# Gate logits by seven products for eight, with the sums of operands on VectorE and GpSimd

### Which function is being tuned?

```python
proj = x @ w_in                      # q k v z | u v_g z_g | q_c z_c | g_logit, 3 x 2048 wide
y_a = moba_attention(q, k, v) * silu(z)
y_g = spatial_gating(u, v_g) * silu(z_g)
y_c = memory_attention(q_c, mem_k, mem_v) * silu(z_c)
gates = sigmoid(g_logit)             # three gates for each of 2048 channels
merged = (gates[0] * (y_a @ w_branch_attn) + gates[1] * (y_g @ w_branch_sgu)
          + gates[2] * (y_c @ w_branch_mem))
x = layer_norm(DN_ALPHA * x + merged @ w_out)
```

### Which lines change?

The gate logits of two blocks of channels (index f) and two halves of rows make a 2 x 2 product with K cut in two. The change forms it from seven block products of 8 steps (56 matmuls of 128x512 where 64 stood), in 24 units (8 pairs of blocks, 3 branches). Five sums of blocks of x are made by VectorE once, two of them in place. For each unit GpSimd loads two weight tiles, makes five sums of weight blocks of 1,024 elements a partition (four instructions), and after them goes on to the next unit's loads. The seven products go through PSUM banks 4 to 7; ScalarE copies two partial results out and VectorE adds them in. Branch products follow in each unit through banks 0 to 3. w_out is cast from DRAM to DRAM during attention, and loaded from there by SyncE's queue from the end of the stage on; the output projection takes the first four row tiles quarter by quarter.

```diff
+    wo_d = nc.dram_tensor("wo_scr", [4, 128, 16, 512], BF16).ap()
...
+        x11, x12, x21, x22 = xT[:, 0:8, 0:512], xT[:, 8:16, 0:512], xT[:, 0:8, 512:1024], xT[:, 8:16, 512:1024]
+        xsum = [P(8 * i, 4096).rearrange("p (k t) -> p k t", k=8) for i in range(3)]
+        gate = [[P(24 + 4 * f + 2 * half, 512, F32) for half in range(2)] for f in range(2)]
+        acc = [[P(32 + 4 * f + 2 * half, 512, F32) for half in range(2)] for f in range(2)]
+        t_one, t_two, t_ten = P(40, 512, F32), P(42, 512, F32), P(58, 512, F32)
+        t_mul = [rden[:], otmp[:]]
+        gw = [P(kb, 7168).rearrange("p (m k n) -> p m k n", m=7, k=8) for kb in (44, 60)]
+        wbr_sb = [P(kb, 2048).rearrange("p (f k n) -> p f k n", f=2, k=8) for kb in (76, 80)]
+        wbr_0 = R_MG[:, 8192:10240].rearrange("p (f k n) -> p f k n", f=2, k=8)
+        wbr_at = lambda n: wbr_sb[n % 2] if n else wbr_0
...
+        wo_at = [[P(44, 7168), R_XT[:, 0:7168], R_XT[:, 8192:15360], P(60, 7168)][q].rearrange("p (k n) -> p k n", n=512) for q in range(4)]
+        wo_end = [[P(74, 1024), R_XT[:, 7168:8192], R_XT[:, 15360:16384], P(58, 1024)][q].rearrange("p (k n) -> p k n", n=512) for q in range(4)]
+        wo_kc = lambda q, kc: wo_end[q][:, kc - 14, :] if kc >= 14 else wo_at[q][:, kc, :]
+        rr = [R_Y[:, i * 4096:(i + 1) * 4096].bitcast(F32) for i in range(6)] + [P(16, 2048, F32), P(24, 2048, F32)]
+        lng_b, lnb_b = P(0, 2048, F32), P(8, 2048, F32)
...
+                if 2 <= hd < 6:
+                    h.dma_start(out=wo_d[hd - 2], in_=wo[hd - 2]).then_inc(st_wo[hd - 2].handle, st_wo[hd - 2].up(by=16))
+
+            def load_gw(n):
+                pr, br = divmod(n, 3)
+                if n >= 2:
+                    e.wait_ge(pe_g, n - 2, 6)
+                for f in range(2):
+                    if n == 1:
+                        e.wait_ge(pe_proj, "qc", 6 + f, 1)
+                    s = l_gw[n % 2][f]
+                    h.dma_start(out=gw[n % 2][:, 2 * f:2 * f + 2, :, :].rearrange("p m k n -> p (m k) n"), in_=wA[72 + br * 16 + 2 * pr + f]).then_inc(s.handle, s.up(n, by=16))
+
+            def sum_w(n):
+
+                w = gw[n % 2]
+                e.wait_ge(l_gw[n % 2][0], n)
+                e.wait_ge(l_gw[n % 2][1], n)
+                if n == 1:
+                    e.wait_ge(pe_proj, "zc", 7, 1)
+                h.tensor_tensor(out=w[:, 4], in0=w[:, 0], in1=w[:, 3], op=ALU.add).then_inc(pool_ws.handle, pool_ws.up(n, 0))
+                h.tensor_tensor(out=w[:, 5:7], in0=w[:, 0:2], in1=w[:, 2:4], op=ALU.add).then_inc(pool_ws.handle, pool_ws.up(n, 1))
+                e.wait_ge(pool_ws, n, 1)
+                h.tensor_tensor(out=w[:, 1], in0=w[:, 1], in1=w[:, 0], op=ALU.subtract).then_inc(pool_ws.handle, pool_ws.up(n, 2))
+                h.tensor_tensor(out=w[:, 2], in0=w[:, 2], in1=w[:, 3], op=ALU.subtract).then_inc(pool_ws.handle, pool_ws.up(n, 3))
+
+            def load_wbr(n):
+                pr, br = divmod(n, 3)
+                if n in (1, 2):
+                    e.wait_ge(pe_mem, "pv", 3, 1, 1)
+                elif n >= 3:
+                    e.wait_ge(pe_br, n - 2, 3)
+                for f in range(2):
+                    s = l_wbr[n % 2][f]
+                    h.dma_start(out=wbr_at(n)[:, f], in_=wbr[br, 2 * pr + f]).then_inc(s.handle, s.up(n, by=16))
 
             for c in range(4):
                 stream(("qc", 2 * c), ("qc", 2 * c + 1), ("zc", 2 * c), ("zc", 2 * c + 1))
                 if c == 1:
                     e.wait_ge(dve_fin, 7, 1, "y")
                     e.wait_ge(pe_att, "pv", 7, NU - 1)
+                    load_gw(0)
                     load_wbr(0)
-                    load_wbr(1)
-            stream(("g0", 0), ("g1", 0), ("g2", 0))
-            for fc in range(1, 16):
-                stream(("g0", fc), ("g1", fc), ("g2", fc))
-                if fc + 1 < 16:
-                    load_wbr(fc + 1)
-                if fc in (3, 6, 9):
-                    e.wait_ge(pe_mem, "pv", 3, 1, 1)
-                    e.wait_ge(dve_mem, 3, 1, "y1")
-                    load_wo(fc // 3 - 1)
-            e.wait_ge(pe_proj, "g2", 15, 1)
-            load_wo(3)
+            sum_w(0)
+            for n in range(1, 24):
+                load_gw(n)
+                load_wbr(n)
+                sum_w(n)
...
+            def load_row(tt):
                 h.dma_start(out=rr[tt], in_=xown[tt]).then_inc(l_rr[tt].handle, l_rr[tt].up(tt, by=16))
-                if tt == 2:
-                    h.dma_start(out=lng_b, in_=lng_d.partition_broadcast(128)).then_inc(l_lng.handle, l_lng.up(by=16))
-                    h.dma_start(out=lnb_b, in_=lnb_d.partition_broadcast(128)).then_inc(l_lnb.handle, l_lnb.up(by=16))
+
+            def load_wo(q):
+                e.wait_ge(st_wo[q])
+                h.dma_start(out=wo_at[q], in_=wo_d[q][:, 0:14, :]).then_inc(l_wo[q][0].handle, l_wo[q][0].up(by=16))
+                h.dma_start(out=wo_end[q], in_=wo_d[q][:, 14:16, :]).then_inc(l_wo[q][1].handle, l_wo[q][1].up(by=16))
+
+            e.wait_ge(pe_br, 21, 3)
+            load_row(0)
+            load_row(1)
+            e.wait_ge(pe_g, 22, 6)
+            load_wo(0)
+            e.wait_ge(pe_br, 22, 3)
+            load_row(2)
+            load_row(3)
+            e.wait_ge(pe_g, 23, 6)
+            load_wo(1)
+            load_wo(2)
+            h.dma_start(out=lng_b, in_=lng_d.partition_broadcast(128)).then_inc(l_lng.handle, l_lng.up(by=16))
+            h.dma_start(out=lnb_b, in_=lnb_d.partition_broadcast(128)).then_inc(l_lnb.handle, l_lnb.up(by=16))
+            load_row(6)
+            e.wait_ge(pe_br, 23, 3)
+            load_row(4)
+            load_row(5)
+            e.wait_ge(dve_mrg, 23, "out", 1, 1)
+            load_wo(3)
+            load_row(7)
...
+            G_BESIDE = {(0, 0): (0, 1), (0, 1): (2, 3), (1, 0): (4, 5), (1, 1): (6,)}
+
+            def gate_product(n, m):
+
+                bank, w, part, moving = [(4, 4, "a", xsum[0]), (5, 0, "b", xsum[1]), (6, 3, "c", xsum[2]), (5, 1, "b+", x22),
+                                         (6, 2, "c+", x11), (4, 6, "a+", x12), (7, 5, "d", x21)][m]
+                if m == 0:
+                    e.wait_ge(dve_xs, 0)
+                    e.wait_ge(pool_ws, n, 0)
+                    banks.take(e, (4,), ("g", n, "a"), (dve_g, n, "11"))
+                elif m == 1:
+                    e.wait_ge(dve_xs, 1)
+                    e.wait_ge(l_gw[n % 2][0], n)
+                    banks.take(e, (5,), ("g", n, "b"), (dve_g, n, "b-w"))
+                elif m == 2:
+                    e.wait_ge(dve_xs, 2)
+                    e.wait_ge(l_gw[n % 2][1], n)
+                    banks.take(e, (6,), ("g", n, "c"), (dve_g, n, "c+s"))
+                elif m == 3:
+                    e.wait_ge(act_g, n, "s2")
+                    e.wait_ge(pool_ws, n, 2)
+                elif m == 4:
+                    e.wait_ge(dve_g, n, "w")
+                    e.wait_ge(pool_ws, n, 3)
+                elif m == 5:
+                    e.wait_ge(act_g, n, "s1")
+                    e.wait_ge(dve_xs, 3)
+                    e.wait_ge(pool_ws, n, 1)
+                else:
+                    e.wait_ge(dve_xs, 4)
+                    banks.take(e, (7,), ("g", n, "d"), (dve_g, n, "22"))
+                for kc in range(8):
+                    i = h.matmul(PS[bank][:, :], lhsT=gw[n % 2][:, w, kc, :], rhs=moving[:, kc, :], start=kc == 0 and m not in (3, 4, 5), stop=kc == 7, skip_group_check=m in (3, 4, 5))
+                i.then_inc(pe_g.handle, pe_g.up(n, m))
...
-            for fc in range(16):
-                if fc >= 1:
-                    for br in range(3):
-                        proj(PAIR, "g%d" % br, fc, 0)
-                        proj(PAIR, "g%d" % br, fc, 1)
-                for half in range(2):
-                    for br in range(3):
-                        e.wait_ge(l_wbr[fc % 2][br], fc)
-                        e.wait_ge(dve_mem, 3, 1, "y1")
-                        b = banks.take(e, (3 * half + br,), ("br", fc, half, br), (dve_mrg, fc, half, "m%d" % br))
-                        for kc in range(8):
-                            i = h.matmul(PS[b][:, :], lhsT=wbr_sb[fc % 2][br][:, kc, :], rhs=Y[:, br * 8 + kc, half * 512:(half + 1) * 512], start=kc == 0, stop=kc == 7)
-                        i.then_inc(pe_br.handle, pe_br.up(fc, half, br))
+            for n in range(24):
+                for m in range(7) if n else ():
+                    gate_product(n, m)
+                pr, br = divmod(n, 3)
+                for i, (f, half) in enumerate(B_TILES):
+                    e.wait_ge(l_wbr[n % 2][f], n)
+                    e.wait_ge(dve_mem, 3, 1, "y1")
+                    b = banks.take(e, (i,), ("br", n, i), (dve_mrg, n, "mul", f, half))
+                    for kc in range(8):
+                        o = h.matmul(PS[b][:, :], lhsT=wbr_at(n)[:, f, kc, :], rhs=Y[:, br * 8 + kc, half * 512:(half + 1) * 512], start=kc == 0, stop=kc == 7)
```

(209 more changed lines are left out.)

11 lines of the change are left out of this document (1 added, 10 removed).

### Where does the old version spend its time?

How to read it: one execution, slowest core, us unless ns; L and a number is a source line. 1 busy time by engine, 2 the same in 40 slices (tenths; PEclk the granted TensorE clock), 3 DMA queues, 4 the chain that set the end, 5 groups by cost and what they waited for, 6 DMA issues and landing times.

```text
span 1652.5 us, 24662 instructions; the slowest of 8 cores (1650.1 to 1652.5 us)
## 1 busy us (share of the span) xinstructions
PE 1632.5 (99%) x9096; PEld 828.7 (50%) x9096; DVE 623.3 (38%) x1205; ACT 409.4 (25%) x692; POOL 115.0 (7%) x221
## 2 busy tenths in 40 slices
PE   8999999999999999999999999999999999999997
PEld 3444555555555456665655444444444444444443
DVE  2973121111112255655555343412212212212686
ACT  2210100100100366676766322311111111111000
POOL 3100000000000000000000100001111101100000
PEclk9999999999999999999999999999999999999998
DMA  9997445444473876676775543457475674442932
GB/s 140 177 175 127 110 84 90 87 93 89 88 124 66 165 153 148 142 140 150 161 162 103 88 74 55 67 83 124 75 114 92 92 116 72 77 81 56 257 136 77
DMA packets 75363, 186.21 MB, mean 113 GB/s; under 512 B 9328, under 2 KB 38768, under 8 KB 69360
## 3 DMA queue, kind: packets, MB, share of 16 engines
q0 software_dynamic: 31248, 110.18, 43.2%
q1 hardware_dynamic: 44000, 74.46, 16.6%
HBM read 269.09 MB, written 25.69 MB: 178 GB/s over the span
## 4 chain that ended last, share of the span: by engine, by line
PE 97%; DMA 1%; DVE 0%; POOL 0%; issue 0%; DVEq 0%; ACT 0%; ACTq 0%; POOLq 0%
PE ps L582 40%; PE ps L622 10%; PE ps L786 10%; PE ps L637 10%; PE ps L796 7%; PE ps L684 4%; PE ps L662 4%; PE ps L566 3%; PE ps L558 3%; PE ps L630 2%; PE ps L548 1%; DMA R_MG<-wBvg 1%; PE ps L540 1%; PE ps L696 0%; PE ps L752 0%; PE ps L740 0%
## 5 line engine op out<-in xcount | busy, mean ns | idle before, releaser
L582 PE MATMUL ps<-R_XT,R_P 128*128 128x512 bf16 x3072 | 721.2, 379 | 0.8 <-ACT R_P L846 0.6
L582 PEld LDWEIGHTS ps<-R_XT,R_P 128*128 128x128 bf16 x3072 | 297.4, 98 | 321.9 <-issue 1.4
L903 ACT ACTIVATE R_P<-ps 128x512 bf16<-128x512 f32 (+2 forms) x320 | 169.0, 557 | 28.5 <-PE ps L662 20.2
L786 PE MATMUL ps<-R_Y,R_P 128*128 128x512 bf16 x768 | 168.4, 379 | 0.0
L637 PE MATMUL ps<-R_MG,R_P 128*128 128x512 bf16 x768 | 168.1, 379 | 0.0
L622 PE MATMUL ps<-R_P,R_Y 128*128 128x384 bf16 x1024 | 167.7, 326 | 0.0
L941 ACT ACTIVATE R_P<-ps 128x512 f32<-128x512 f32 x96 | 57.3, 597 | 418.4 <-PE ps L582 418.4
L1286 DVE TENSOR_TENSOR rden<-ps,R_P 128x512 f32<-128x512 f32 x32 | 22.1, 692 | 320.7 <-PE ps L786 320.5
L622 PEld LDWEIGHTS ps<-R_P,R_Y 128*128 128x128 bf16 x1024 | 100.2, 98 | 67.1
L1185 DVE TENSOR_TENSOR R_P<-R_P 128x512 bf16<-128x512 bf16 (+2 forms) x336 | 113.8, 371 | 29.7 <-ACT R_P L903 23.3
L786 PEld LDWEIGHTS ps<-R_Y,R_P 128*128 128x128 bf16 x768 | 75.1, 98 | 90.9 <-issue 0.5
(11 more groups left out here) (126 smaller groups left out, 1086.9 us busy)
## 6 DMA issues: line engine op xcount, KB each, us to landing
R_P<-wA POOLq DMA_DIRECT2D x96, 512.0 KB, 6.8
R_P<-xc POOLq DMA_DIRECT2D x8, 1536.0 KB, 14.8
R_P<-wbr POOLq DMA_DIRECT2D x48, 256.0 KB, 4.6
R_MG<-v_scr SPq DMA_DIRECT2D x8, 1056.0 KB, 21.3
R_MG<-kT_scr SPq DMA_DIRECT2D x8, 1024.0 KB, 20.8
v_scr<-R_P SPq DMA_DIRECT2D x16, 396.0 KB, 6.3
kT_scr<-R_P SPq DMA_DIRECT2D x8, 768.0 KB, 4.4
R_Y<-wA POOLq DMA_DIRECT2D x8, 512.0 KB, 18.6
```

Of the source, the lines that this page charges most:

```text
L582: i = h.matmul(PS[bank_of[name]][:, :], lhsT=ws[sl][:, kc, :], rhs=xT[:, kc, half * 512:(half + 1) * 512], start=kc == 0, stop=kc == 15)
L786: i = h.matmul(PS[b][:, :], lhsT=wbr_sb[fc % 2][br][:, kc, :], rhs=Y[:, br * 8 + kc, half * 512:(half + 1) * 512], start=kc == 0, stop=kc ...
L903: h.activation(out=pT[k % NP][:, 0:w], in_=PS[banks.of("s", hd, ui)][:, 0:w], func=AF.Exp, scale=SCALE_A).then_inc(act_exp.handle, act_exp ...
```

### What were the times without the change?

| | us |
|---|---|
| time, median of 3 (1654.92 to 1886.87) | 1654.97 |
| profiled execution, its own time | 1654.09 |
| its span on the slowest core | 1652.5 |
| TensorE matmuls busy | 1632.5 (99%) |
| VectorE busy | 623.3 (38%) |
| ScalarE busy | 409.4 (25%) |
| GpSimd busy | 115.0 (7%) |

### What happened to the run time?

Slower: a run takes 1.5% more time than it did.

The kernel takes 1680.3 us (median of 9) against 1655.74 us (median of 10) for the one before. The ratio is 1.0146, 95% interval 1.0116 to 1.0176: 1.5% slower. The medians are over all executions, and the ratio leaves out those in which one die or both ran at a clearly lower clock (up to 1961.32 us after, 1886.87 us before). The profiled execution had its slowest core at 1676.3 us and its fastest at 1641.7 us; before, all cores lay between 1650.1 and 1652.5 us.

A forecast was written before the change was run, and what follows sets the result against it. TensorE bounds the kernel, but GpSimd would pace the gates: 1,028 us start, 39 us, 21 cycles of 485 us, 14 us give 1,566 instead of 1,530; 1,655 + 36 = 1,691. Forecast 1,690 us, 8 in 10 between 1,612 and 1,730.

The forecast's parts named there:

- the term that made the prediction slower: Gate stage: GpSimd's cycle of loads and sums sets 23.1 us a unit, where TensorE alone needs 19.0 us.
- the case within 2%: Whole kernel: the time stays within 2% of the kernel before; chance 0.27.
- that of over 2% slower: Whole kernel: slower than the kernel before by over 2%; chance 0.45.
- One product of eight goes, 41.4 us: Gate logits: 8 matmuls fewer in each of 24 units, 192 at 0.216 us, 41.4 us less if TensorE stays fed.
- GpSimd's round of 23.1 us against TensorE's 19.0: Gate stage: loads with issue 10.6 us plus sums 12.5 us make 23.1 us a unit, against 88 matmuls in 19.0 us.
- The other way, GpSimd at VectorE's pace, so that TensorE never waits: Gate stage: GpSimd adds bfloat16 as fast as VectorE, giving 1,614 us; faster by over 2% had 0.28.
- the fast bound: GpSimd's sums in the gate stage: 5,120 elements at VectorE's pace, 6.9 us a unit.
- the slow one: GpSimd's sums in the gate stage: half of VectorE's pace, 13.8 us a unit.
- Everything ahead of the gates stays as it was: Stages before the gates: the gates start near 1,028 us, with no term for the casts of w_out.
- No loss at the stage's border: Start of the gate stage: the sum held no term for a loss between attention and the gate units.
- The output projection keeps its time: Output projection: it keeps its 110.5 us, as its weights move at up to 286 GB/s.

### Why the direction was right and the reason wrong

The prediction was 1,690 us, slower, because GpSimd's round of loads and sums would take 23.1 us a unit and starve TensorE. The changed kernel took 1680.3 us. The direction was right and the time was 10 us off, but that is luck: the term that made the prediction slower did not occur, and another, which was in no term, took its place. The measured 1.5% also lay in the case within 2%, which had 0.27, and not in that of over 2% slower, which had 0.45.

**The main cause of the outcome.** The loss comes from the cast of w_out from DRAM to DRAM in four heads of attention. It shares the DMA engines with the mask loads: in a head with a cast the DMA engines were busy throughout, and the masks of 256 KB and less took 33.3 to 35.3 us from issue to landing, where the medians before were 17.0 to 20.8 us. VectorE's mask multiply and TensorE's value matmuls wait for them, 37.9 us on the slowest core, and the granted clock had a mean of 0.79 and 0.80 in the two windows of 40 us in which TensorE stood longest. The casts alone, added to the kernel before, made it 1701.55 us, a ratio of 1.0277 (1.0251 to 1.0304). Moved out of attention into the gate stage, they left the changed kernel at 1637.05 us, 1.2% faster than before. Cutting each 2 MB cast in four pieces in the same heads changed nothing: 1679.05 us. Whether the masks queue for the DMA engines or for the memory behind them, no run separates.

**Point by point.**

- *One product of eight goes, 41.4 us.* Right: a unit took 12.09 us of gates and 6.91 us of branches, 19.0 us, and TensorE had no wait in 23 units of the profiled slowest core.
- *GpSimd's round of 23.1 us against TensorE's 19.0.* This step failed, by the size of both terms. The sums measured 10.7 us where 12.5 was taken, and from the loads' issue to the sums it took 8.4 us in a typical round (7.8 to 9.7 us over the stage) where 10.6 was taken. The round was 19.1 us, on the profiled slowest core mostly paced by TensorE itself, and TensorE never waited for it there. The mechanism is real: with one sum of 2.12 us made twice (and the cast already moved to the gate stage) the kernel went from 1637.05 to 1688.36 us, all of the 24 x 2.12 us. The prediction placed the round 4 us a unit beyond the edge, and it lay on it.
- *The other way, GpSimd at VectorE's pace, so that TensorE never waits.* GpSimd did not reach that pace, and on this core TensorE still never waited for it. GpSimd took 4.05 us for 2,048 bfloat16 elements a partition; VectorE took 1.22 us for the same shape in its sums of x. The prediction had taken VectorE's float32 pace as the fast bound and half of it as the slow one, 6.9 and 13.8 us for a unit's sums; the measured 10.7 us lies between. The Trainium skill (GPSIMD Engine Reference, section 3, Performance versus the Vector engine) has 4,497 ns against 2,293 ns for 2,048 float32 elements; for bfloat16 here the gap was 3.3 times rather than twice, as VectorE took 1.22 us and GpSimd still 4.05 us. By those float32 figures the sums had been put at 11.2 us, an estimate nearer to the measured 10.7 us than the 12.5 us that was taken.
- *Everything ahead of the gates stays as it was.* This step failed too, and it is the large miss. The sum had the gates start at 1,028 us as before, and on core 1 they started at 1,080.4 us. It gave the casts no term, though the change puts four 2 MB writes and their 4 MB reads there. The profile before had the warning: in attention the DMA engines were already busy for a share of 0.73 from 600 to 900 us, with a 256 KB mask landing only after 17.0 us.
- *No loss at the stage's border.* Some 14 us were lost there. From the last value matmul of attention to the end the profiled cores took 734.7 us before and 707.0 us after: 27.7 us less, not 41.4. Before, TensorE had 32 gate matmuls of the first block left (7.07 us) behind the last ones of memory attention, while VectorE finished it. Now it has used up its seven products by then, and the first branch products waited 11.1 us for VectorE, whose last two reciprocals took 3.4 us each and which also had two sums of x and six of the gates' additions to make around them. Two of its last four multiplications took 2.33 and 1.56 us instead of 0.69, beside GpSimd's sums. After that wait the branch products took 9.68 us instead of 6.91 at a granted clock of 0.74. This reading is from the traces; no kernel was run that removes it.
- *The output projection keeps its time.* Right: from its first matmul to the end 121.4 us after, 122.4 us before, though w_out was loaded only from 1,528.7 us on and through another queue.

So on core 1 of the changed kernel: 52.7 us lost in attention (969.3 against 916.6 us for the start of the last value matmul), 41.4 us gained by the products, some 14 us lost at the border: 25 us in sum, and the core's span went from 1650.1 to 1676.3 us.

### What carries over to other kernels?

Before pricing the new work of a change, list every transfer that it moves, and look at the DMA share and at the landing times in the stage where it goes: bytes that are off every engine's path can still be in front of the loads that the critical engine waits for. Cutting such a transfer in pieces did not help here as long as the bytes stayed in the same stretch. When work goes to a helper engine, write its full round (wait for the load, work, next issue) beside the period of the engine that it feeds; at 19.1 to 19.0 us TensorE did not wait, and in the kernel with the casts beside the loads 2.1 us more were paid in full.

### What did the runs show of the hardware that was not expected?

- Cores that run the same program lost very different amounts to the same contention: the last value matmul started anywhere from 934 to 969 us, where before the eight cores lay within 2 us. With the casts alone in the kernel before it was 938 to 969 us. Which cores lose most is not fixed: core 6 of the changed kernel had a span of 1646.2 us in one execution and 1677.5 us in another. What decides it stays open.
- A wait of TensorE costs more than its length. In the window of 40 us with a wait of 16.4 us the granted clock was 0.79, on average between its levels of 1.2 and 2.4 GHz, and the matmuls of 128x129 took up to 315 ns where 223 ns was the longest before. Over attention on core 1, first changed, then before (length, busy time of TensorE):

```profile
560.00:980.00 420.00, 376.34 (x2818) 219.80 (x2816) 202.81 (x587) 241.32 (x408) 19.42 (x37) 0.95 0.75 145
...
560.00:927.30 367.30, 366.68 (x2817) 216.45 (x2815) 202.56 (x586) 240.74 (x408) 17.41 (x33) 1.00 0.67 140
```

  As many matmuls took 9.7 us more of busy time, and TensorE was idle for 43.0 us more: together the 52.7 us.
- GpSimd's additions of bfloat16 took 2.12 us for 1,024 and 4.05 us for 2,048 elements a partition. While VectorE worked beside it some took 2.4 to 2.6 us instead of 2.12. VectorE paid more: its subtraction with both operands in SBUF (128x512, float32) took 0.69 us the first time, when GpSimd made no sum, and 2.29 us in the mean of 24, at most 3.93 us. Its additions that read one operand from PSUM kept 0.69 us. The group of the subtraction (busy us, mean ns, idle before):

```profile
L1373 DVE TENSOR_TENSOR R_P<-R_P 128x512 f32<-128x512 f32 x24 | 54.9, 2286 | 2.5
```
